# A hybrid conv/pooling trunk layer on eight cores: the order of the normalisation stages and of the first weight loads is changed

### What does this kernel compute?

```python
h = rmsnorm(x, norm1_g)                       # D_MODEL = 2048
b_a, c_a, v_a, v_b, g_a, g_b = split(h @ w_in)
y_a = (b_a * causal_depthwise_conv3(c_a * v_a)) @ w_a_out
y_b = per_group_linear(multiscale_pool(v_b), w_pool) * pool_scale
m = sigmoid(g_a + b1) * y_a + sigmoid(g_b + b2) * y_b
x = x + m @ w_o
h2 = rmsnorm(x, norm2_g)
x = x + (silu(h2 @ w_gate) * (h2 @ w_up)) @ w_down   # D_FF = 5632
return rmsnorm(x, final_g)
```

### What does the change do?

The first four weight jobs are no longer issued together: one is issued at the start, the other three when the last loads of x have landed. The reciprocal of the norm is split from its statistics. In the last W_o block the scaling of tile i-1 is put behind the add of tile i, and the transposes and the copy of tile i-2 behind those, inside the loop instead of after it; the matmuls of this block use banks 0 to 3 and the transposes banks 4 to 7, and the copies alternate between ScalarE and VectorE. In the last down block the scaling and store of tile i-1 are put behind the add of tile i.

```diff
-            for _ in range(NSLOT):
-                issue_job()
+            issue_job()
...
+            def norm_rstd(col, npart):
                 em.op("dve", lambda e: e.reciprocal(out=rstdb[0:npart, col:col + 1], in_=rsb[0:npart, col:col + 1]),
                       reads=[r_rs[col]], writes=[r_rstd[col]])
 
             def norm_to_T(col, src_ap, src_res, npart, hbuf, hres, q, dstT, dst_res, c0, evac):
+                norm_rstd(col, npart)
...
+                if ti == NTOK:
+                    em.wait_tokens("pool", [t for r_ in r_xt for t in r_.w])
+                    for _ in range(NSLOT - 1):
+                        issue_job()
             pending()
...
-            n2_stage2 = []
+            n2_stage2 = {}
+
+            def n2_step(i):
+                if i < 0:
+                    return
+                n2_stage2[i] = norm_to_T(9 + i, x1[:, i, :], [r_x1[i]], 128, hb2[i], r_hb2[i], 2 + (i % 2),
+                                         mg, R["mg"], i * 128, "act" if i % 2 == 0 else "dve")
+
+            def n2_step2(i):
+                if i < 0:
+                    return
+                n2_stage2[i]()
+
...
-                    b = next_bank()
+                    b = next_bank() if db < 3 else i % 4
...
                     if db == 3:
-                        col = 9 + i
-                        norm_stats(col, x1[:, i, :], [r_x1[i]], 128)
-                        n2_stage2.append(norm_to_T(col, x1[:, i, :], [r_x1[i]], 128, hb2[i], r_hb2[i], i % 4,
-                                                   mg, R["mg"], i * 128, "act"))
-
-            for st2 in n2_stage2:
-                st2()
+                        norm_stats(9 + i, x1[:, i, :], [r_x1[i]], 128)
+                        n2_step(i - 1)
+                        n2_step2(i - 2)
+            n2_step(NTOK - 1)
+            n2_step2(NTOK - 2)
+            n2_step2(NTOK - 1)
...
             def final_norm(i):
+                if i < 0:
+                    return
...
-                norm_stats(col, x1[:, i, :], [r_x1[i]], 128)
+                norm_rstd(col, 128)
...
                         if gi == G - 1 and db == 3:
-                            final_norm(i)
-
+                            norm_stats(17 + i, x1[:, i, :], [r_x1[i]], 128)
+                            final_norm(i - 1)
+
+            final_norm(NTOK - 1)
```

### Where does the old version spend its time?

The page is one execution under the profiler, slowest core; times in us unless marked ns, Lnnn a source line. Parts: engine busy times, 40 slices in busy tenths (PEclk is TensorE's granted clock), DMA queues, the critical chain, the costliest instruction groups (busy, mean ns, idle before and its releaser), DMA issues.

```text
span 1721.9 us, 19440 instructions; the slowest of 8 cores (1713.1 to 1721.9 us)
## 1 busy us (share of the span) xinstructions
PE 1570.0 (91%) x7615; PEld 730.1 (42%) x7761; DVE 395.6 (23%) x526; ACT 212.2 (12%) x330; POOL 50.7 (3%) x100
## 2 busy tenths in 40 slices
PE   0399999999999998939999999999999999999991
PEld 0344444444444443424444444444444444444440
DVE  0722224522222212330011210112110022000234
ACT  0411111211111100251000000000000000000013
POOL 0000000000000000000000000000000000000000
PEclk9999999999999999969999999999999999999996
DMA  9624433443443357233444334452344533444304
GB/s 163 214 55 74 74 62 65 76 85 65 84 77 67 72 148 166 53 74 59 82 92 82 66 66 81 83 102 49 71 77 73 102 62 70 74 74 92 67 25 171
DMA packets 17964, 146.15 MB, mean 85 GB/s; under 512 B 2164, under 2 KB 2244, under 8 KB 2244
## 3 DMA queue, kind: packets, MB, share of 16 engines
q0 software_dynamic: 13680, 116.40, 37.4%
q1 hardware_dynamic: 4196, 28.49, 4.5%
HBM read 252.89 MB, written 8.39 MB: 152 GB/s over the span
## 4 chain that ended last, share of the span: by engine, by line
PE 84%; DMA 6%; ACT 3%; issue 3%; DVE 2%; SPq 0%; DVEq 0%; ACTq 0%
PE ps L408 84%; DMA arenaA<-x_c 3%; ACT arenaC L347 2%; DMA arenaC<-x_c 2%; ACT arenaB L375 1%; DMA prm_rows<-conv_w 1%; DMA prm_rows<-conv_b 0%; DVE arenaC L359 0%; DVE arenaA L628 0%; DMA prm_rows<-b_gate 0%; DVE arenaA L565 0%; PE ps L370 0%; DVE arenaA L378 0%; ACT rsb L352 0%; DVE rstdb L355 0%
## 5 line engine op out<-in xcount | busy, mean ns | idle before, releaser
L408 PE MATMUL ps<-arenaB,wring 128*128 128x512 bf16 x2759 | 607.0, 380 | 10.2 <-ACT arenaB L375 7.2
L408 PE MATMUL ps<-arenaA,wring 128*128 128x512 bf16 (+1 forms) x2701 | 519.9, 350 | 5.6 <-DVE arenaA L378 1.6
L408 PEld LDWEIGHTS ps<-arenaB,wring 128*128 128x128 bf16 x2816 | 275.9, 98 | 340.5 <-issue 9.5
L408 PEld LDWEIGHTS ps<-arenaA,wring 128*128 128x128 bf16 x2752 | 241.7, 98 | 283.6 <-issue 5.7
L408 PE MATMUL ps<-wring,arenaC 128*128 128x512 bf16 x1380 | 303.1, 379 | 1.5
L408 PEld LDWEIGHTS ps<-wring,arenaC 128*128 128x128 bf16 x1408 | 137.8, 98 | 166.1
L615 DVE TENSOR_TENSOR arenaC<-ps,arenaC 128x512 bf16<-128x512 f32 x88 | 60.9, 692 | 562.7 <-PE ps L408 562.7
L613 ACT ACTIVATE arenaC<-ps 128x512 f32<-128x512 f32 x88 | 52.5, 597 | 775.7 <-PE ps L408 775.7
L628 DVE TENSOR_TENSOR arenaA<-ps,arenaA 128x512 f32<-128x512 f32 x128 | 88.5, 692 | 203.6 <-PE ps L408 200.3
L408 PE MATMUL ps<-wring,arenaB 128*128 128x512 bf16 x502 | 113.8, 387 | 7.3 <-DVE arenaA L565 4.3
L303 POOL DMA_DIRECT2D wring<-wpack x95 | 50.3, 530 | 1557.4 <-PE ps L408 1557.1
(11 more groups left out here) (39 smaller groups left out, 234.7 us busy)
## 6 DMA issues: line engine op xcount, KB each, us to landing
wring<-wpack POOLq DMA_DIRECT2D x53, 1024.0 KB, 7.8
wring<-wpack POOLq DMA_DIRECT2D x16, 1408.0 KB, 9.8
wring<-wpack POOLq DMA_DIRECT2D x16, 1344.0 KB, 11.3
wring<-wpack POOLq DMA_DIRECT2D x10, 1536.0 KB, 13.0
arenaC<-x_c SPq DMA_DIRECT2D x8, 1024.0 KB, 6.5
arenaA<-x_c SPq DMA_DIRECT2D x8, 1024.0 KB, 5.9
out<-arenaB SPq DMA_DIRECT2D x8, 1024.0 KB, 3.9
arenaC<-norm_g SPq DMA_DIRECT2D x2, 1024.0 KB, 5.8
```

Of the source, the lines that this page charges most:

```text
L408: ins = e.matmul(out_ap, lhs_fn(k), rhs_fn(k), start=(k == 0), stop=(k == nk - 1))
```

### What were the times without the change?

| what | us |
|---|---|
| time, median of 2 (1723.78 to 1724.67) | 1724.22 |
| the profiled execution: its time / span of its slowest core | 1723.51 / 1721.9 |
| TensorE matmul busy | 1570.0 (91%) |
| VectorE / ScalarE busy | 395.6 / 212.2 |
| start of the first projection matmul | 86.77 |
| add of the first tile in the last W_o block, start | 707.77 |
| first feed-forward matmul, start | 770.45 |
| add of the first tile in the last down block, start | 1667.40 |

### Faster or slower?

The edit saved 1.7% of the run time.

The changed kernel takes 1695.24 us against 1723.91 us: ratio 0.983, 95% interval 0.9819 to 0.9841, so 1.7% faster, inside the 2% band. The profiled execution took 1696.40 us, its slowest core's span was 1694.9 us.

What follows compares the result with a forecast made beforehand. The prediction took TensorE to bound the kernel except at the start, norm 2 and the end. It summed 1724 - 27 (start) - 17.5 (end) + 8.5 (norm 2 restarts) = 1688 us, range 1672 to 1702.

Steps and rivals of the forecast that it cites:

- Norm 2 gets longer: Norm 2 block: matmul groups wait for copies into shared `mg`, feed-forward start stays about 770, restarts cost about 8.5 us.
- The slow restart of TensorE: Norm 2 block: after idling, 48 matmuls took 1.9 us more than at full rate; five restarts cost about 8.5 us.
- The warning case of the prediction: Start gives nothing and five waiting norm 2 groups run at half rate, about 25 us lost: near 1732 us; chance 0.02.
- The start: Kernel start: with one weight job ahead, x is issued near 17, first tile there near 24, saving 27 us.
- The end: Last down block: pipelined scaling at about 3.5 us a tile moves 19 us forward, denser stores cost 1.5; saving 17.5 us.
- The sum: Whole kernel: start, end and norm 2 terms added, 1724 - 27 - 17.5 + 8.5 = 1688 us.
- the side that was given 0.45: Whole kernel: time within 2% of the kernel before, chance 0.45.
- the 2% that was given 0.53: Whole kernel: faster than the kernel before by over 2%, chance 0.53.

### Why was the prediction right, and where its terms were off?

The main cause of the outcome: the change takes 23 us off the start by keeping three weight jobs out of the way of x, and 14.5 us off the end by letting VectorE scale one tile while ScalarE measures the next; but its reordering of norm 2, meant to overlap copies with matmuls, makes that block 8.2 us longer (62.7 to 70.9 us), because the copies and the matmuls share one dependence. What is left, 27 us of span and 28.7 us of time, is 1.7%.

- **Norm 2 gets longer, about 8.5 us: right in mechanism and size.** The prediction read from the emitter that all of `mg`, the buffer that holds the input of W_o and then that of the feed-forward part, is one resource, so that the matmuls of a tile wait for the copy of a tile three back, although they read other columns. It put the next group 4.9 us (copy on VectorE) or 5.6 us (on ScalarE) behind the end of the one before; the trace has 4.8 to 5.5. It shows five such waits of 3.7 to 4.5 us, and five groups that take 5.3 to 6.3 us instead of 3.6. With one resource for each tile, and nothing else changed, the block takes 38.5 us and the kernel 1659.3 us; with the old order put back it takes 62.7 us and the kernel 1685.5 us. So the software pipeline and the split together are worth 24 us in this block, and the shared resource turns that into a loss of 8. The old order with the split was not run; an estimate from the trace of the kernel before puts up to 7 of the 24 us down to the split alone.
- **The slow restart of TensorE: right, with a slip in the sum.** The price, 1.9 us, was read from one run of 48 matmuls after an idle 3.23 us in the kernel before. Five of them are 9.5 us, not the 8.5 that was added. The 112 matmuls of the block's last seven groups take 34.6 us in the changed kernel and 25.2 us with one resource for each tile, a difference of 9.4 us. The granted clock over the groups that waited is 0.55 to 0.67 in the one and 1.00 over the same groups in the other. The warning case of the prediction, that the five groups run at half rate throughout, was priced at 25 us; at 3.45 us a group it is 17, which would have left the time near 1724 us and not at 1732. The Trainium skill, "TensorE: Matmul & The Clock Gate", section "What's actually happening", says that the throttled state is the default and that activity releases it; the trace of the changed kernel agrees over the first wait and its group: the granted clock is 0.50 in the last us of the wait and in the first 5.4 us of the group, and 1.00 in the transposes behind it.
- **The start, 27 us foretold, 23.2 measured: mechanism right, term too large.** With four jobs issued at once again, the first projection matmul stands at 87.6 instead of 63.6 us and the kernel takes 1717.7 us. The step that was mis-sized is when x comes: x was put at 17 us and its first full tile at 24; it was issued at 19.55, when the small parameter loads ahead of it were through, each of which waits for the one before, and its tile was used at 27.33. What follows kept its length, as foretold: 36.3 us from there to the first matmul, 35.4 before. It is not paced by VectorE alone, though: two loads of x that had to wait for a free buffer (5.2 and 5.3 us) stand in its chain. Issuing x at 4.67 by freeing the chain of small loads brought the first tile only to 23.5 and the first matmul to 62.1. So what remains at the first tile is probably the share of the DMA engines that the first weight job and the gain row take; no run took these away. The Trainium skill, "DMA: Bandwidth & Descriptors", section "Issuing engines are not separate DMA queues", says that transfers started by different engines run on the same 16 DMA engines and interleave; the trace agrees, with 155 to 157 GB/s in the first 16 us in either order.
- **The end, 17.5 us foretold, 14.5 measured: a wait was missed.** The prediction moved the last scaling some 19 us forward, at VectorE's 3.5 us a tile, and took 1.5 off for denser stores. The 1.5 came true: from the last scaling's start to the end of the span it is 8.1 us instead of 6.6. But the last scaling moved only 16.0 us, measured from the first add of this block. (VectorE's wait for the statistics, on which the prediction built, is real, 23.7 us before and 1.7 after; it stands at the reciprocal and not in the row that was cited.) Every store writes the resource `out`, so each waits until the one before has landed, 3.9 us apiece, and with two output buffers that, not VectorE's 3.5 us, sets the pace at 3.83 us a tile. With a resource for each store a tile took 3.31 us, the end 34.9 us and the kernel 1688.4 us: the chain cost 5.2 us. The clue stood in the source that the prediction used for `mg`.
- **The sum** gave 36 us; the three terms measured 23.2 + 14.5 - 8.2 = 29.5, and 2.4 us of small growth elsewhere leaves 27.0 of span. That growth lies partly in a place that neither the text before the change nor the prediction counts: TensorE waits in the first W_o blocks too, 6.8 us in all before and 7.7 after. Both mis-sized terms erred to the fast side, which is why the time, 1695 us, lies above the 1688 foretold but within its range of 1672 to 1702; the gain of 1.7% fell on the side that was given 0.45, just short of the 2% that was given 0.53.

### What carries over to other kernels?

Before a loop is software-pipelined, look at the granularity of what its stages depend on: the same new order lost 8 us in this block with one dependence for the whole buffer and gained 24 with one for each tile, and the same pattern on the output serialised the stores for 5 us. When the first data of a kernel arrives late, ask first what else was queued at the start: holding back three weight jobs was worth 23 us, while issuing the first data 15 us earlier among the remaining traffic was worth 1.5 at the first matmul, hardly more than the scatter.

### What did the runs show of the hardware?

The restart is not a fixed price. With all four weight jobs issued at the start again, the same block has, on the core whose trace was taken, waits of the same length, but they end differently (timeline, TensorE):

```profile
719.73 6.39 PE L411 MATMUL ps<-wring,arenaB 128*128 128x512 bf16 x16 [3.86 <-ACT arenaB L378]
...
730.83 3.61 PE L411 MATMUL ps<-wring,arenaB 128*128 128x512 bf16 x16 [3.82 <-DVE arenaB L381]
...
739.81 4.90 PE L411 MATMUL ps<-wring,arenaB 128*128 128x512 bf16 x16 [4.47 <-ACT arenaB L378]
```

After 3.82 us of idleness one group ran at full rate and another, after 3.86, at little better than half; the block was 68.6 us long there instead of 70.9, and the five groups account for the difference. It is not the four jobs that do it by themselves: on the other seven cores of the same execution the same group, after 3.82 to 3.85 us, took 5.29 to 5.30 us. What decides it was not tested.

Nor does the clock fall only while the engine idles. In the changed kernel it fell within the first wait (1.00 from 694.8 to 696.8, 0.50 from 697.6 to 704.0). Over the second wait, 705.9 to 709.6, it was 1.00, and it was still 1.00 in the first us of the group that followed; from 711.6 to 713.6, with matmuls without a gap, it was 0.50.
